# Hybrid SSM, band-attention, memory and expert layer: memory scores of the samples in 32-column quarters placed among the output products, part of the band's output products moved, and the last expert block added by one-hot products

### What does this kernel compute?

```python
# 1. mixer: SSM branch and band-attention branch, one output projection
cat = jnp.concatenate([rms_norm(y_s, out_norm_ssm), rms_norm(y_att, out_norm_att)], axis=-1)
y = y + cat @ w_out                                  # (t, 1024) @ (1024, 1024)
...
# 2. cross-attention, 4 heads of 256, into 256 memory rows; each sample sequence has its own memory
s = jnp.einsum('bqhd,bkhd->bhqk', q, mem_k).astype(F32) * MEM_HEAD_DIM ** -0.5
p = jax.nn.softmax(s, axis=-1)
o = jnp.einsum('bhqk,bkhd->bqhd', p, mem_v).reshape(bsz, t, D_MODEL)
y = y + o @ w_mem_o
...
# 3. mixture: two of 32 SwiGLU experts for each row
h = jax.nn.silu(xt @ wg) * (xt @ wu)
acc = acc + ge[:, None] * (h @ wd).astype(F32)
y = y + acc
```

### What was edited?

- Memory attention of the samples: each head now has a quarter of 32 PSUM rows (two sequences of 16 rows), and multiplies only its own two key chunks and its own 256 value columns; the four groups need 16 score products and 16 value products each of 256 columns. The group's value products go to one bank instead of two, and two turns replace eight.
- The memory output products, the turns behind them and the router products are interleaved with these groups (`MEM_OUT`), where they stood behind them.
- The mixer's output products of tiles 0 and 1 move from the samples' band steps to the last four prompt pairs (`PAIR_OUT`); the band steps keep one product each where they had two. The sums of squares that they need are taken in two parts.
- The last expert block's rows are no longer scattered: a one-hot matrix for each tile, holding the routing weight, multiplies them (`last_block_rows`), so the scratch can be read back once the block before has been stored. The scratch is zeroed earlier, on a ScalarE-issued transfer. The reading back uses three buffers that are free by then instead of five, and the two additions are shared among VectorE, ScalarE and GpSimd.

```diff
-OUT_FILL = [[]] + [[("oS", i), ("oA", i)] for i in range(8)] + [[("oS", 8)], []]
+PAIR_OUT = {m: [("oS", m - 12), ("oA", m - 12)] for m in range(12, 16)}
+SCALED = {"oS": (2, 3, 5, 6, 7), "oA": (1, 4, 8, 9, 10)}
+OUT_FILL = [[]] + [[(kind, i)] for i in range(4, 8) for kind in ("oS", "oA")] + [[("oS", 8)], []]
...
+MEM_OUT = [[("mo", 0)], [("mo", 1)], [("mo", 2), ("x2T", 0), ("x2T", 1)], [("rt", 0), ("mo", 3)], [("mo", 4), ("x2T", 2), ("x2T", 3)],
+           [("rt", 1), ("mo", 5)], [("mo", 6), ("x2T", 4), ("x2T", 5)], [("rt", 2), ("mo", 7)], [("mo", 8), ("x2T", 6), ("x2T", 7)],
+           [("rt", 3), ("mo", 9)], [("x2T", 8), ("x2T", 9)], [("rt", 4)]]
...
+        if m == 11:
+            o.append(("ss", 0))
+        o += PAIR_OUT.get(m, [])
...
+            def last_weights():
+                pe.wait_ge(S["tables_ready"], 2)
+                pe.wait_ge(drained["tab"], 2)
+                for j in range(2):
+                    for t in range(NT):
+                        last = nc.tensor.matmul(banks[:, 5, 0:1], slot_hot[1][:, j, t, :], last_w[:, j, t:t + 1],
+                                                start=(j == t == 0), stop=(j == 1 and t == NT - 1))
+                last.then_inc(moe["tab_rest"], 1)
+            def last_block_rows():
+                pe.wait_ge(S["table_parts_ready"], 4)
+                k = NB_MAIN - 1
+                for t in range(NT):
+                    for c in range(2):
+                        if 2 * t + c >= 5:
+                            pe.wait_ge(moe["y_ready"], 2 * t + c - 4)
+                        if t == 0:
+                            pe.wait_ge(moe["ye_ready"], 2 * k + 1 + c)
+                        nc.tensor.matmul(banks[:, (0, 1, 2, 3, 5)[(2 * t + c) % 5], :], last_hot[:, t, :], ye[k % 2][:, c * 512:(c + 1) * 512],
+                                         start=True, stop=True).then_inc(moe["oh_done"], 1)
...
             for t in range(NT):
+                if t >= 3:
+                    sp.wait_ge(moe["both_added"], t - 2)
                 rows = moe_dram.ap().rearrange("(j t p) d -> t p j d", j=2, p=P)[t]
-                sp.dma_start(yg[t], rows).then_inc(moe[f"yg_landed{t}"], 16)
+                sp.dma_start(yg[t % 3], rows).then_inc(moe[f"yg_landed{t % 3}"], 16)
 
...
-                    pe.wait_ge(S["branch_scaled"], 2 * NT if (kind, i // 2) == ("oA", NT - 1) else 2 * NT - 1)
+                    pe.wait_ge(S["branch_scaled"], SCALED[kind][i // 2])
...
+                if m == 11:
+                    pe.wait_ge(S["sq_ready"], 4)
+                    square_sums(0, [(br, j) for br in range(2) for j in range(2)])
+                out_products(PAIR_OUT.get(m, []))
...
-            pe.wait_ge(S["qblk2_ready"], 1)
-            for i in range(7):
-                if i < 4:
-                    ps = claim(pe, ("mS", n + i))
-                    for b2 in range(2):
-                        b = 2 * i + b2
-                        pe.wait_ge(S[f"kc{b % 4}"], 16 * mem_loads(b))
-                    for k in range(8):
-                        for b2 in range(2):
-                            b = 2 * i + b2
-                            last = nc.tensor.matmul(ps[64 * b2:64 * b2 + 64, 0:NM], qblk2[:, b, k, :], mkc[b % 4][:, k, :],
-                                                    start=(k == 0), stop=(k == 7))
-                    last.then_inc(product_ready, 1)
-                if 0 <= i - 1 < 4:
-                    mem_turn(n + i - 1)
-                if 0 <= i - 2 < 4:
-                    pe.wait_ge(drained["mPT"], n + i - 1)
-                    for c in range(2):
-                        ps = claim(pe, ("smPV", 2 * (i - 2) + c))
-                        for b2 in range(2):
-                            b = 2 * (i - 2) + b2
-                            pe.wait_ge(S[f"vc{b % 4}"], 16 * mem_loads(b))
-                        for k in range(2):
-                            for b2 in range(2):
-                                b = 2 * (i - 2) + b2
-                                last = nc.tensor.matmul(ps[64 * b2:64 * b2 + 64, :], mPT[(n + i - 2) % 4][:, k, 64 * b2:64 * b2 + 64],
-                                                        mvc[b % 4][:, k, 512 * c:512 * c + 512], start=(k == 0), stop=(k == 1))
-                        last.then_inc(product_ready, 1)
-                if 0 <= i - 3 < 4:
-                    for c in range(2):
-                        j = 2 * (i - 3) + c
-                        ps = claim(pe, ("smT", j)).rearrange("p (a b) -> p a b", a=4)
-                        pe.wait_ge(drained["smPV"], j + 1)
-                        for a in range(4):
-                            last = nc.tensor.transpose(ps[:, a, :], sm_rows[(i - 3) % 2][:, (4 * c + a) * P:(4 * c + a + 1) * P], ident)
-                        last.then_inc(product_ready, 1)
-            wo2 = [w_at(13), w_at(14)]
-            pe.wait_ge(drained["mPV"], n)
-            pe.wait_ge(drained["smT"], NB)
...
+                wo2 = w_at(13 + i % 2, i < 2)
+                pe.wait_ge(*((drained["mPV"], 4 * (i // 2) + 4) if i < 8 else (drained["smT"], NB // 2)))
...
+            pe.wait_ge(S["qblk2_ready"], 1)
+            for i in range(7):
+                if i < 4:
+                    ps = claim(pe, ("mS", n + i))
+                    for b2 in range(2):
+                        b = 2 * i + b2
+                        pe.wait_ge(S[f"kc{b % 4}"], 16 * mem_loads(b))
+                    for k in range(2):
+                        for b2 in range(2):
+                            for h in range(MH):
+                                last = nc.tensor.matmul(ps[32 * h:32 * h + 32, 0:NM], qblk2[:, i, b2, 2 * h + k, :],
+                                                        mkc[(2 * i + b2) % 4][:, 2 * h + k, :], start=(k == b2 == 0), stop=(k == b2 == 1))
+                    last.then_inc(product_ready, 1)
+                mem_out(i)
+                if 0 <= i - 1 < 4:
+                    mem_turn(n + i - 1)
+                if 0 <= i - 2 < 4:
+                    pe.wait_ge(drained["mPT"], n + i - 1)
+                    ps = claim(pe, ("smPV", i - 2))
+                    for b2 in range(2):
+                        b = 2 * (i - 2) + b2
+                        pe.wait_ge(S[f"vc{b % 4}"], 16 * mem_loads(b))
+                    for k in range(2):
+                        for b2 in range(2):
+                            for h in range(MH):
+                                last = nc.tensor.matmul(ps[32 * h:32 * h + 32, 0:MD], sm_pt[i % 2][b2][:, k, 32 * h:32 * h + 32],
+                                                        mvc[(2 * i - 4 + b2) % 4][:, k, MD * h:MD * h + MD],
+                                                        start=(k == b2 == 0), stop=(k == b2 == 1))
+                    last.then_inc(product_ready, 1)
+                if 0 <= i - 3 < 4:
+                    ps = claim(pe, ("smT", i - 3)).rearrange("p (a b) -> p a b", a=4)
+                    pe.wait_ge(drained["smPV"], i - 2)
+                    for a in range(2):
+                        last = nc.tensor.transpose(ps[:, a, :], sm_rows[(i - 3) % 2][:, a * P:(a + 1) * P], ident)
+                    last.then_inc(product_ready, 1)
...
+            act.wait_ge(S["zero_set"], 1)
+            act.dma_start(moe_dram.ap().rearrange("(a p) d -> p a d", p=P), spread(zeros.unsqueeze(1), [P, 2 * NT, D])
+                          ).then_inc(S["zero_landed"], 16)
...
-                act.wait_ge(moe["y_ready"], t + 1)
+                act.wait_ge(moe[f"yg_landed{t % 3}"], 16 * (t // 3 + 1))
+                A(yg[t % 3][:, 1, :], yg[t % 3][:, 1, :], ACT.Copy, scale=w12[:, 1, t:t + 1]).then_inc(moe["second_scaled"], 1)
+            for t in range(NT):
+                act.wait_ge(moe["y_ready"], 2 * t + 2)
                 act.dma_start(y_out[t * P:(t + 1) * P, :], xr[:, t, :]).then_inc(moe["y_out"], 16)
...
-                rows_out(k)
+                if k < NB_MAIN - 1:
+                    rows_out(k)
...
+            for t in range(NT):
+                pool.wait_ge(moe["first_added"], t + 1)
+                pool.wait_ge(moe["second_scaled"], t + 1)
+                g.tensor_tensor(xr[:, t, :], xr[:, t, :], yg[t % 3][:, 1, :], ALU.add).then_inc(moe["both_added"], 1)
...
+            def mem_out_sums(step):
+                for kind, i in MEM_OUT[step]:
+                    if kind == "mo":
+                        mem_sum(i)
+                    elif kind == "x2T":
+                        turn_out("x2T", i, norm_ffn)
+                    else:
+                        behind_routes(i)
+            for i in range(7):
+                if i < 4:
+                    mem_in(n + i)
+                mem_out_sums(i)
+                if i < 4:
+                    mem_out(n + i)
+                if i >= 3:
+                    smt_out(i - 3)
+            for step in range(7, 12):
+                mem_out_sums(step)
 
             n2 = 2 * NT
...
+            def last_one_hots():
+                dve.wait_ge(moe["tab_rest"], 2)
```

(206 more changed lines are left out.)

105 lines of the change are left out of this document (54 added, 51 removed).

### Where does the old version spend its time?

One profiled execution on the slowest core, in us unless ns is written; L12 is line 12 of the kernel. 1 busy time (PEld: TensorE's weight loads), 2 busy tenths in 40 slices (PEclk: granted clock), 3 DMA queues, 4 the chain that ended last, 5 costly groups with the idle time before them and its releaser, 6 DMA issues.

```text
span 1018.2 us, 13170 instructions
## 1 busy us (share of the span) xinstructions
PE 891.7 (88%) x4892; PEld 517.6 (51%) x4892; DVE 394.6 (39%) x1057; ACT 207.6 (20%) x490; POOL 152.8 (15%) x217
## 2 busy tenths in 40 slices
PE   5999989797899899999998978999899999891950
PEld 2444455453546644454546944455866656560520
DVE  1733474836445843433434411334552111110105
ACT  1411141221434613310212412011011111110110
POOL 0223300000024700400111200010111111110000
PEclk9999989899999979999998989999899999996985
DMA  9652322355530624522513156810669999998767
GB/s 353 259 104 58 98 90 83 105 194 157 172 156 1 270 103 175 221 101 93 216 64 124 42 220 234 372 42 21 239 248 426 425 425 423 424 421 372 300 262 310
DMA packets 42847, 213.94 MB, mean 210 GB/s; under 512 B 7057, under 2 KB 13721, under 8 KB 30289
## 3 DMA queue, kind: packets, MB, share of 16 engines
q1 hardware_dynamic: 33648, 188.56, 47.3%
q0 software_dynamic: 8416, 21.92, 6.7%
q10 hardware_dynamic: 720, 2.62, 0.6%
HBM read 195.36 MB, written 22.96 MB: 214 GB/s over the span
## 4 chain that ended last, share of the span: by engine, by line
PE 71%; DMA 14%; DVE 8%; SPq 3%; ACT 2%; issue 2%; POOLq 0%; POOL 0%; DVEq 0%; ACTq 0%
PE banks L797 29%; PE banks L527 9%; PE banks L1214 7%; DMA arena<-in_exp_gu 6%; PE banks L539 4%; DMA arena<-in_exp_dn 3%; PE banks L827 3%; SPq L693 2%; DVE arena L1761 2%; DMA arena<-moe_scratch 2%; PE banks L1153 1%; PE banks L546 1%; DMA arena<-in_x_t 1%; PE banks L1167 1%; PE banks L914 1%
## 5 line engine op out<-in xcount | busy, mean ns | idle before, releaser
L797 PE MATMUL banks<-arena 128*128 128x512 f32 (+1 forms) x816 | 351.7, 583 | 6.5 <-DVE arena L2172 3.0
L797 PEld LDWEIGHTS banks<-arena 128*128 128x128 f32 x816 | 152.5, 193 | 171.9 <-issue 166.5
L527 PE MATMUL banks<-arena 128*64 128x256 f32 (+2 forms) x1024 | 126.1, 399 | 31.2 <-DMA arena<-in_exp_gu 31.2
L527 PEld LDWEIGHTS banks<-arena 128*64 128x64 f32 (+2 forms) x1024 | 88.8, 146 | 73.7 <-issue 46.0
L1761 DVE TENSOR_TENSOR arena<-arena 128x16 f32<-128x16 f32 (+13 forms) x219 | 83.4, 381 | 84.9 <-ACT arena L1483 31.8
L1214 PE MATMUL banks<-arena 128*128 128x512 f32 x160 | 70.6, 595 | 0.6 <-DVE arena L2202 0.6
L539 PE MATMUL banks<-arena 128*64 128x512 f32 (+2 forms) x256 | 62.4, 599 | 8.3 <-ACT arena L1569 7.6
L2462 DVE SCALAR_TENSOR_TENSOR arena<-arena,banks 128x256 f32<-128x256 f32 x17 | 7.2, 421 | 147.0 <-ACT arena L1564 147.0
L1605 POOL TENSOR_SCALAR arena<-arena 128x2 f32<-128x2 f32 (+5 forms) x32 | 7.2, 224 | 359.8 <-ACT arena L1549 122.3
L1723 POOL DMA_INDIRECT moe_scratch<-arena,out_idx x17 | 17.3, 1016 | 207.8 <-ACT arena L1574 207.8
L1214 PEld LDWEIGHTS banks<-arena 128*128 128x128 f32 x160 | 29.7, 190 | 34.8 <-issue 34.8
(11 more groups left out here) (297 smaller groups left out, 1014.3 us busy)
## 6 DMA issues: line engine op xcount, KB each, us to landing
arena<-in_exp_gu SPq DMA_DIRECT2D x32, 2048.0 KB, 20.7
arena<-in_exp_dn SPq DMA_DIRECT2D x32, 1024.0 KB, 23.5
arena<-in_dense_w SPq DMA_DIRECT2D x14, 2048.0 KB, 9.7
arena<-in_ck_t SPq DMA_DIRECT2D x8, 1024.0 KB, 7.5
arena<-in_cv SPq DMA_DIRECT2D x8, 1024.0 KB, 5.5
arena<-in_cmk_t SPq DMA_DIRECT2D x8, 1024.0 KB, 8.1
arena<-in_cmv SPq DMA_DIRECT2D x8, 1024.0 KB, 5.5
arena<-in_x_rows SPq DMA_DIRECT2D x2, 2560.0 KB, 14.1
```

What stands on the lines that cost most here:

```text
L527: last = nc.tensor.matmul(banks[r0:r0 + n, 2 + half, 0:FF], x[:, k, r0:r0 + n], w[:, k, half * FF:(half + 1) * FF], start=(k == 0), stop=( ...
L797: last = nc.tensor.matmul(ps[:, 0:n], lhs(i), rhs(i), start=(i == 0), stop=(i == k - 1))
```

### What were the times without the change?

| | |
|---|---|
| time, median of 3 runs | 1023.47 us (1022.66 to 1024.13) |
| the profiled execution's own time, and its span | 1020.06 us, 1018.2 us |
| TensorE (PE) busy | 891.7 us, 88% |
| VectorE (DVE), ScalarE (ACT), GpSimd (POOL) busy | 394.6, 207.6, 152.8 us |
| chain that ended last | PE 71%, DMA 14%, DVE 8%, SyncE's queue 3% |
| DMA moved | 213.94 MB, mean 210 GB/s over the span |
| DMA rate in slices of 25.5 us from 764 to 942 us | 421 to 426 GB/s |

### What was expected?

TensorE was taken to bound the kernel at both places where products change. The sum: 1023.5 - 28 (samples' memory stage) + 2 (band) - 10 (tail) is about 987 us, with a range of 977 to 1000 us.

### What happened to the run time?

Faster: a run takes 3.1% less time than it did.

The kernel after takes 989.46 us (988.77 to 990.27, 4 runs) against 1023.07 us (1020.57 to 1024.13, 4 runs) of the kernel before: a ratio of 0.9686, 95% interval 0.9667 to 0.9704. The two medians differ by 33.6 us (their quotient is 0.9671, inside the interval); the ratio stands for 32 us.

What follows compares the result with a forecast made beforehand.

Steps and rivals of the forecast that it cites:

- the samples' memory attention: Samples' memory stage: scores and values halve to 1.8 us, output products between groups cover waits for loads; 28 us off.
- The step that failed at the end: Tail after the last down product: scatter off the path, three tiles land early, last addition some 16 us behind; 10 us off.
- The step that failed in the band: Samples' band steps: moved products fill 3 us of a gap, shorter steps wait about 1 us each in five; 2 us added.
- The experts: Expert stage, a stream of weights waiting for buffers TensorE frees: moves earlier as a whole by whatever is won ahead.
- The other side: Interleaved stage: router and softmax block each other, expert weights start late; gives back 35 us or more, 1026 us; slower 0.03.

### Why the total was right, and two of its terms were not

The forecast was 987 us (977 to 1000), the measured time 989.46 us. It was the sum of three terms: 28 us off in the samples' memory attention, 2 us added in the band attention of the samples, 10 us off at the end. The first was right; the other two were wrong by 7 and some 9 us in opposite directions, so a good part of the closeness of the total is luck. It also started from 1023.5 us, the median of three executions; later series of 7 and 15 executions of the same kernel had medians of 1021.54 and 1020.85 us.

**The main cause: the samples' memory attention, 27.0 us of the 30.3 that the two spans differ.** The stage from its first score product to the first turn behind the last output product went from 124.0 to 97.0 us: TensorE is busy for 18.0 us less, and its 9.0 us of waiting are gone. Two things do it, and each is worth more with the other. The products in quarters of 32 columns nearly halve TensorE's time (3.62 us to 1.93 for a group's scores, 3.65 to 1.94 for its values): with each of them issued twice in the new order, the kernel took 14.5 us more. The output products between the groups hide the loads of keys and values: with them put back behind the groups, and the narrow products kept, the kernel took 18 us more, and TensorE waited 12.4 us for transfers. Alone, the narrow products shorten the stage by 9.6 us (to 114.4), since faster products come sooner to the same transfers, and the new order with the products issued twice shortens it by 13.2 us (to 110.8); together it is 27.0, 4 us more than the sum.
**The step that failed at the end: three tiles were to land while TensorE finished and be added at once, with the last addition 16 us behind the last down product, 10 us off.** It came 24.4 us behind, where it had been 26.6. What was left out is that each engine goes through 14 empty iterations of the overflow loop between its last block and its additions, 6.3 us on ScalarE, 8.0 on VectorE, 8.7 on TensorE. The old tail had them too, but there they ran while the last block was scattered and read back: without them the kernel before was unchanged (ratio 0.9992, 0.9970 to 1.0013), the kernel after 6 us faster (983.06 us), its last addition 18.2 us behind the last down product. No run isolates the remaining 2 us. The chain of waits of the kernel without the loops goes through a transfer of the first three tiles, which lands 2.7 us behind the last down product and not ahead of it, and then through the last tile, which waits for a buffer: after GpSimd's addition frees it, its load takes 5.0 us to land there, and 6.3 us in the kernel after. With the whole tail put back as it was, the time did not change measurably (ratio 0.9675, 0.9642 to 0.9707, against 0.9686, 0.9667 to 0.9704): the traces show 2.2 us lost behind the last down product and 3.0 us won ahead of it, 1.3 of them before the first expert product. The 6.31 us of ScalarE are 0.45 us for each iteration, several times either figure; an iteration has more than one such step, and no run here isolates one.

**The step that failed in the band: moving the products was to gain 3 us in the gap behind the last pair and to cost about 5 us in waits for keys, 2 us slower in sum.** The gain was mis-sized: it was 8.6 us by the traces, not 3. The move is worth about 5 us: with it undone the kernel took 994.76 us, ratio 0.9739 against 0.9686. The waits for keys came, 1.70, 0.69, 0.41 and 1.03 us, 3.8 us in all; that mechanism was right. But the longer steps had waits for VectorE of their own (three of 0.60 us and one of 0.91), which went away and which the forecast did not count, the wait of 2.67 us behind the last pair disappeared whole, and less ran at the lower clock behind it (the small sums there took 1.28 us at a granted clock of 1.00 instead of 2.29 us at 0.50). From the first sums of squares to the last turn of the band steps the traces show 111.3 us against 116.1 with the move undone, 4.8 us; with the 3.8 us of waits that is the gain of 8.6. Against the kernel before, the span shows only 2.9 us of this at the start of the memory stage, since 1.9 us were lost earlier, among the first prompt pairs. TensorE's wait for ScalarE there was 1.98 us instead of 1.53, and the eight 512-column matmul records behind it took 6.26 us at a granted clock of 0.57 instead of 4.84 us at 0.75. The first goes with the new zeroing transfer: the wait was 1.96 to 1.98 us in the five kernels that have it and 1.53 to 1.54 in the three that do not. By what mechanism is not shown. The second does not follow it: from the end of that wait to the end of the eight records, three of the five kernels with it took 7.9 to 8.1 us and two 6.5, and the three without it 6.5 to 6.6.

**The experts.** That their stage moves as a whole was right: from the first expert product to the end of the last down product all eight kernels took 248.7 to 251.4 us, whenever they began, with TensorE's waits for expert weights at 30 to 32 us in each. Between the kernels before and after it grew by 1.4 us, which lies within that spread; what was won ahead of it arrived at the end.

**The other side** (router and softmax blocking each other on VectorE, or expert weights coming late) would have ended at 1026 us and did not occur: VectorE was busy for 32.2 of the stage's 97.0 us and TensorE never waited for it there; its waits for expert weights were 30.4 us, where the kernel before had 31.9.

### What carries over to other kernels?

Making products narrower next to loads that are already waited for wins less by itself, since part of what is saved turns into waiting; put independent products between them in the same step (here 9.6 us from the narrow products alone, 27.0 us with both). When work is moved off a long wait and onto the path behind a loop, list everything that each engine's program has between its last instruction and the new one, above all control flow that costs nothing today because something longer hides it. Before adding new waits to a shortened step, subtract those that the long step has now.

### What did the runs show of the hardware?

- An iteration that does nothing but compare and skip costs 0.45 us on ScalarE (6.31 us for 14, with the load of the loop's count ahead of them), 0.57 on VectorE (8.00 us) and 0.62 on TensorE (8.73 us), and leaves no instruction in the busy times: the groups of waits put it down to "issue".
- Behind a wait of 6.55 us a group of products ran at a granted clock of 0.50, that is 1.2 GHz, and took 3.64 us instead of 1.90; behind one of 4.45 us it was 0.54 and 3.44 us instead of 1.93. Behind one of 1.38 us a group of the same size took 1.93 us. A wait for a transfer was thus paid for a second time, 1.7 and 1.5 us here.
- Four column groups of 32 shared the array nearly as fully as two of 64 did: 32 records of 256 columns took 1.93 us, and the same number in two groups of 64 took 3.62 us, 1.88 times as long.
